# Which engine makes the rests of two branch weight tiles during attention, in a decoder block

**Profile.** The page is one execution under the profiler, slowest core; times in us unless marked ns, Lnnn a source line. Parts: engine busy times, 40 slices in busy tenths (PEclk is TensorE's granted clock), DMA queues, the critical chain, the costliest instruction groups (busy, mean ns, idle before and its releaser), DMA issues.

```text
span 1636.0 us, 21137 instructions
## 1 busy us (share of the span) xinstructions
PE 1541.1 (94%) x7287; PEld 1209.9 (74%) x7287; DVE 1152.1 (70%) x1808; ACT 742.2 (45%) x1214; POOL 633.0 (39%) x436
## 2 busy tenths in 40 slices
PE   4897899989999999899999988899999999999998
PEld 2693378778888878554688876688888888888886
DVE  4776899998485757777546668766666666846787
ACT  5324623145556555677302264433333333454545
POOL 1410157844344343554000024677666667600000
PEclk9999999999999999999999999999999999999999
DMA  9572067751121222202344440233333333495565
GB/s 327 182 291 65 31 235 262 259 172 54 50 71 34 77 65 92 76 1 53 109 150 154 155 154 26 88 105 103 116 96 96 105 101 96 159 366 194 194 193 180
DMA packets 161395, 218.36 MB, mean 133 GB/s; under 512 B 11678, under 2 KB 93721, under 8 KB 161308
## 3 DMA queue, kind: packets, MB, share of 16 engines
q1 hardware_dynamic: 153242, 200.45, 37.3%
q10 hardware_dynamic: 8066, 16.78, 2.7%
HBM read 161.09 MB, written 55.59 MB: 132 GB/s over the span
## 4 chain that ended last, share of the span: by engine, by line
PE 83%; DVE 9%; ACT 3%; issue 2%; SPq 1%; POOL 1%; DMA 0%; DVEq 0%; ACTq 0%; POOLq 0%
PE pp L551 23%; PE pp L553 23%; PE pp L552 23%; PE pp L1728 3%; PE pp L1905 3%; PE pp L1722 2%; DVE arena L2323 2%; PE pp L2049 2%; PE pp L1985 2%; SPq L694 1%; PE pp L1895 1%; DVE h_raw L2293 1%; DMA arena<-in_w_ada 0%; DVE cb_sum L2704 0%; ACT arena L1307 0%
## 5 line engine op out<-in xcount | busy, mean ns | idle before, releaser
L1101 POOL TENSOR_TENSOR wp_sum<-raw 128x512 f32<-128x512 f32 x105 | 148.4, 1421 | 307.0 <-PE pp L553 305.7
L551 PE MATMUL pp<-cb_hi,wp_hi 128*128 128x512 f32 x616 | 242.2, 393 | 16.5 <-DVE wp_lo L2692 10.5
L552 PE MATMUL pp<-cb_lo,wp_hi 128*128 128x512 f32 x616 | 241.1, 391 | 0.0
L553 PE MATMUL pp<-cb_hi,wp_lo 128*128 128x512 f32 x616 | 241.0, 391 | 0.0
L2692 DVE TENSOR_TENSOR wp_lo<-wp_sum,wp_hi 128x512 fp32r<-128x512 f32 x110 | 126.2, 1149 | 142.1 <-ACT wp_hi L1550 141.9
L949 POOL TENSOR_TENSOR e_lo<-arena,e_hi 128x1024 fp32r<-128x1024 f32 (+1 forms) x38 | 96.7, 2546 | 220.2 <-ACT e_hi L1192 220.2
L551 PE MATMUL pp<-hT_hi,e_hi 128*128 128x512 f32 x416 | 168.3, 405 | 7.3 <-POOL hT_lo L941 5.9
L2345 DVE TENSOR_SCALAR_CACHE_REDUCE arena<-arena,bound 128x384 bf16<-128x384 f32 (+2 forms) x192 | 169.5, 941 | 0.7
L553 PE MATMUL pp<-hT_hi,e_lo 128*128 128x512 f32 x416 | 164.3, 395 | 0.0
L552 PE MATMUL pp<-hT_lo,e_hi 128*128 128x512 f32 x416 | 164.2, 395 | 0.0
L1550 ACT ACTIVATE wp_hi<-wp_sum 128x512 fp32r<-128x512 f32 x110 | 69.3, 632 | 187.9 <-POOL wp_sum L1101 187.9
(11 more groups left out here) (279 smaller groups left out, 3455.2 us busy)
## 6 DMA issues: line engine op xcount, KB each, us to landing
arena<-in_w_ada SPq DMA_DIRECT2D x48, 512.0 KB, 8.1
hid_in<-hidden_combos SPq DMA_DIRECT2D x77, 256.0 KB, 3.2
arena<-in_w_in SPq DMA_DIRECT2D x33, 512.0 KB, 3.9
raw<-down_combos SPq DMA_DIRECT2D x55, 256.0 KB, 2.7
arena<-in_w_ffn_down SPq DMA_DIRECT2D x11, 1024.0 KB, 6.7
down_combos<-arena SPq DMA_DIRECT2D x22, 512.0 KB, 5.3
raw<-in_w_ffn_up SPq DMA_DIRECT2D x22, 512.0 KB, 4.6
hidden_combos<-hid_sum SPq DMA_DIRECT2D x22, 512.0 KB, 3.6
```

The lines of the kernel that those rows point to most:

```text
L551: nc.tensor.matmul(out, ah, bh, start=start and k == 0, stop=False)
L552: nc.tensor.matmul(out, ah, bl, start=False, stop=False)
L553: last = nc.tensor.matmul(out, al, bh, start=False, stop=stop and k == len(pairs) - 1)
L1101: pool.tensor_tensor(wp_sum[n % 4], ff_weight(p, m, a), ff_weight(p, m, b), op).then_inc(sum_ready, 1)
```

**Timings so far.**

| | before |
|---|---|
| median of 3 runs, us | 1640.69 |
| profiled execution, its own time, us | 1637.89 |
| its span in the profile, us | 1636.0 |
| granted TensorE clock, mean | 0.986 |
| TensorE busy (PE) | 1541.1 us, 94% |
| VectorE busy (DVE) | 1152.1 us, 70% |
| ScalarE busy (ACT) | 742.2 us, 45% |
| GpSimd busy (POOL) | 633.0 us, 39% |

**Computes.**

```python
attn = dsa_attention(q, k, v, qi, ki, wi, rel_bias)
y_attn = attn @ w_branch_attn[layer]
rec = hgrn2(rq, rf, ri, lower_bounds[layer]).astype(x.dtype)
rec = rmsnorm(rec, rec_norm_w[layer]).reshape(B, S, REC_WIDTH) * jax.nn.silu(rg)
y_rec = rec @ w_branch_rec[layer]
g_attn, g_rec = jnp.split(jax.nn.sigmoid(gates), 2, axis=-1)
mixed = (g_attn * y_attn + g_rec * y_rec) @ w_out[layer]
```

```python
s = jnp.einsum('bqgrd,bqkgd->bqgrk', qg, ksel).astype(jnp.float32) * attn_scale + bias
s = jnp.where(valid[:, :, None, None, :], s, -jnp.inf)
p = jax.nn.softmax(s, axis=-1).astype(vsel.dtype)
o = jnp.einsum('bqgrk,bqkgd->bqgrd', p, vsel)
```

**Change tried.** The rests of the two tiles leave VectorE's order and enter GpSimd's, each behind the near sum of the second item of its pair (items 47 and 51). In the branch stage VectorE waits on the count of finished rests before it makes its own next one. The copies on ScalarE stay where they are.

```diff
@@ GpSimd, behind the near sum of item i @@
             if i % 2 and i // 2 in NORM_SLOTS:
                 for t in tokens_of(NORM_SLOTS, i // 2):
                     rec_norm(t)
+            if i % 2 and i // 2 in SPLIT_SLOTS:
+                split_lo(pool, SPLIT_SLOTS.index(i // 2))
@@ VectorE, at the end of pair j of attention @@
             if j >= 10 and j % 4 == 2:
                 attn_rest(j // 4 - 2)
-            if j in SPLIT_SLOTS:
-                split_lo(dve, SPLIT_SLOTS.index(j))
         attn_rest(NT - 2)
@@ VectorE, branch stage, tile m @@
             dve.tensor_tensor(mixT[:, m * SEQ:(m + 1) * SEQ], y_tmp[:, 0, :], y_tmp[:, 1, :], ALU.add).then_inc(mix_ready, 1)
+            dve.wait_ge(lo_ready, m + 2)
             split_lo(dve, m + 2)
```

**After the run.** Change in run time: +0.25%.

The kernel with the change takes 1644.76 us (median of 12 runs, 1641.08 to 1645.77) against 1640.88 us before (12 runs, 1637.4 to 1643.05). The ratio is 1.0025, with a 95% interval of 1.0016 to 1.0034: slower by 3.9 us, with 2.6 to 5.6 us inside the interval.

The account below looks back on a forecast made before the run. Attention was taken as bound by a ring of waits across VectorE, ScalarE and TensorE, not by one engine. Two delays of 2.3 us, about 4.6 us, turn 1640.7 into 1645.3 us, range 1642.0 to 1647.8.

Parts of the forecast that it names:

- two delays of 2.3 us: At the first reads behind the two rests: each read late by GpSimd's rest and near sum, plus a second-sum addition.
- The relief on VectorE: Attention, VectorE: its rest of 1.23 us and its wait for ScalarE's copy fall away, some 2.2 us for each rest.
- something else holds the read: Read of item 48: GpSimd's near sum must wait for copy and rest, so the read starts at 768.95, not 766.80 us.
- The first read: Read of item 48, behind the first rest: starts at about 768.95 us in place of 766.80, 2.15 us later.
- The rest: GpSimd's making of one weight rest, behind ScalarE's copy: taken as 2.5 us, from e_lo rests of 2.62 us mean.
- Both reads together: First reads behind the two rests: 2.15 us late at the first, 2.1 us at the second, without second-sum additions.
- the additions for the second sums: Second near sum of each pair, 0.74 us behind the first: adds some 0.15 us before its softmax, at each rest.
- No slack behind: From the delayed reads to the branch products: softmax and turning wait behind each read, and nothing takes the delay up.

**Why the prediction was right.**

The forecast was 1645.3 us, slower, by two delays of 2.3 us, one at each rest. The median is 1644.76 us, 3.9 us above that of the kernel before, with 2.6 to 5.6 us inside the interval. The traces show 4.79 us where the forecast had 4.6.

**The main cause.** GpSimd works in its order. With the change, the near sum that VectorE needs for its next read of the scores stands behind a rest of 2.35 us, and the rest behind ScalarE's copy. From the read of item 46 (of 0 to 63) to the first branch matmul it takes 34.81 us in place of 30.02 (here and below from one trace of each kernel). With the same two rests on the same engine, only put behind the near sums of one pair later, it took 30.04 us. With each rest made twice at the change's place it took 40.68 us, and the first read behind the rest came 2.42 us later still. So what costs is this work at this place in GpSimd's order; the work on GpSimd does not cost the 4.79 us wherever it stands.

**The relief on VectorE.** The forecast said that VectorE's 1.23 us and its wait for the copy fall away, but that something else holds the read. That is what happened. With the rests one pair later the relief was to be seen: the reads of items 48 and 52 came 2.25 and 3.09 us earlier than before. It too was given back, to 0.13 us by the read of item 56, since later near sums waited behind the rests. Neither place on GpSimd won any time.

**The terms.** The first read was forecast 2.15 us late and was 2.07 (6.36 less 4.29 us behind the read of item 46). The rest was taken as 2.5 us and took 2.35. Both reads together were forecast 4.25 us late without the additions for the second sums, and the second was 4.45 us late (15.57 less 11.12).

**What was mis-sized.** The second sum of each pair was said to add 0.15 us that stays. At the first place it did not stay: the read of item 50 was 2.08 us late, the same as that of item 48. In its place came a term that the forecast did not have. TensorE, without a matmul for 2.87 us, came back at the lower clock (0.50 granted, against 1.00 before). The four weighing matmuls that stand before the turning of item 49 took 1.98 us in place of 1.08, so it turned item 49 later, and the second copy started 2.38 us late and not 2.07. At the second place the second sum did count: the read of item 53 came 0.69 us behind that of item 52, in place of 0.35, and the delay was 0.34 us larger at the first branch matmul than at the read of item 52. So the forecast's two additions of 0.15 us stand where the trace has 0.31 us of the clock and 0.34 us behind the second place. That a clock term which was not forecast stands where a wrong addition stood, so that the total is off by only 0.2 us, is luck.

**The clock can weigh more.** With only the first rest on GpSimd the stretch took 33.73 us: one rest costs 3.71 us, not the half of 4.79. Of this, 1.56 us are lost between the reads of items 52 and 56, where TensorE is busy nearly without a gap, until 783 us at a granted clock of 0.50. With both rests, that slow stretch lies under the second stall, where VectorE waits for GpSimd anyway. How much the lower clock makes of the change's own 4.79 us, beyond the 0.31 us by which it moves the second copy, is open: no kernel kept TensorE busy through the stall.

**No slack behind.** The forecast saw nothing that takes the delay up before the branch products. The delay was 4.70 us at the read of item 56 and 4.79 us at the first branch matmul.

**What to carry to other kernels.**

An engine with a low busy share (here GpSimd, 39%) is not free to take work where it stands in a ring of waits: ask what comes next in its order, and when the operand of the new work comes. Put such work behind the last thing that others wait for soon, and work out the relief on the other engine as far as the next wait, for it may be given back there. A short stall in front of TensorE can cost twice, once as the stall and again as matmuls at the lower clock: here one rest alone on GpSimd made the next read 2.07 us late and cost 3.71 us in the end.

**What the runs showed of the hardware.**

- In the kernel with the change, the matmuls of 3.3 us behind a gap of 2.87 us ran at a granted clock of 0.50: four weighing matmuls took 1.98 us where they took 1.08 before. With the first rest alone on GpSimd, behind a gap of the same 2.87 us, the first two turnings still took the 0.44 us that they take at 1.00, the four weighing matmuls behind them took 1.26 us and the next four 1.97. Behind gaps of 1.60 and 1.59 us, in the kernel where GpSimd waits for the copies and VectorE makes the rests, the clock stayed at 1.00.
- When VectorE and GpSimd both subtracted or added two operands from SBUF at once, the one that came second was held up. A subtraction of 128x512 on VectorE that started 0.8 us into a GpSimd rest, in the kernel with the rests one pair later, took 2.10 us, where eight of its kind had a median of 0.72 us in the kernel before. The Trainium skill says in "SBUF — State Buffer", section "Who interferes with whom", that a VectorE instruction with two SBUF inputs contends with a GpSimd instruction that reads SBUF, and it calls their shared ports an exclusive lock. The trace agrees: GpSimd's rest ended at 774.16 us (771.80 plus 2.36), and the subtraction ended at 774.70 us, 0.54 us behind it. In the change itself VectorE stood idle during both rests, but a subtraction of this kind met the near sums behind the second: it took 1.11 us in place of 0.75, and it too ended 0.54 us behind them (782.22 plus 1.11, against 780.00 plus 2.79).
